# Re-ordering the SSM preparation, buffers and convolution of a two-layer S5, convolution and pooling trunk

**Profile.** One profiled execution on the slowest core, in us unless ns is written; L12 is line 12 of the kernel. 1 busy time (PEld: TensorE's weight loads), 2 busy tenths in 40 slices (PEclk: granted clock), 3 DMA queues, 4 the chain that ended last, 5 costly groups with the idle time before them and its releaser, 6 DMA issues.

```text
span 2051.9 us, 29007 instructions; the slowest of 8 cores (2044.4 to 2051.9 us)
## 1 busy us (share of the span) xinstructions
PE 1946.4 (95%) x10372; PEld 893.2 (44%) x10544; DVE 988.8 (48%) x1437; ACT 630.2 (31%) x1040; POOL 84.9 (4%) x166
## 2 busy tenths in 40 slices
PE   4699999999999999999999979999999999999996
PEld 1245444444444444444444434444444444444443
DVE  6779664444545444422444876444446223233235
ACT  6424762222332103121332258222224110101123
POOL 1001000000000000000000000000000000000000
PEclk9899999999999999999999989999999999999998
DMA  9638741221441133242384864212242220413104
GB/s 234 138 70 158 142 99 21 42 42 21 143 73 31 31 52 74 52 83 33 102 196 92 166 145 82 73 21 42 42 144 42 42 42 7 66 31 52 31 11 164
DMA packets 80171, 160.52 MB, mean 78 GB/s; under 512 B 17696, under 2 KB 50848, under 8 KB 77216
## 3 DMA queue, kind: packets, MB, share of 16 engines
q0 software_dynamic: 22352, 80.19, 23.5%
q1 hardware_dynamic: 55120, 77.41, 12.7%
q10 hardware_dynamic: 2560, 1.05, 0.3%
HBM read 195.68 MB, written 27.39 MB: 109 GB/s over the span
## 4 chain that ended last, share of the span: by engine, by line
PE 89%; ACT 3%; DVE 2%; issue 2%; SPq 2%; DMA 1%; ACTq 1%; DVEq 0%
PE ps L911 85%; PE ps L1068 2%; SPq L697 1%; PE ps L1048 1%; DMA km<-k_mid 1%; ACTq L1297 1%; DVE tmp L1433 1%; ACT sq L1268 1%; DVE tmp L1657 0%; PE ps L1015 0%; PE ps L1019 0%; DMA ud<-stg 0%; PE ps L995 0%; SPq L710 0%; SPq L739 0%
## 5 line engine op out<-in xcount | busy, mean ns | idle before, releaser
L911 PE MATMUL ps<-h,slot 128*128 128x512 bf16 x5255 | 1194.0, 380 | 18.5 <-DVE h L1436 6.9
L911 PEld LDWEIGHTS ps<-h,slot 128*128 128x128 bf16 x5376 | 525.8, 98 | 649.3 <-issue 23.8
L1433 DVE TENSOR_TENSOR actb<-ps,sgf 128x512 bf16<-128x512 f32 x176 | 121.5, 691 | 416.6 <-PE ps L911 396.6
L911 PE MATMUL ps<-actb,slot 128*128 128x512 bf16 x1379 | 304.2, 379 | 1.5
L1415 ACT ACTIVATE sgf<-ps 128x512 f32<-128x512 f32 x176 | 105.0, 597 | 630.3 <-PE ps L911 623.8
L1436 DVE SCALAR_TENSOR_TENSOR acc<-gt,ps 128x512 f32<-128x512 f32 x180 | 123.4, 687 | 238.2 <-PE ps L911 236.4
L1408 ACT ACTIVATE gt<-ps,hb 128x512 f32<-128x512 f32 x192 | 131.0, 687 | 332.8 <-PE ps L911 332.7
L911 PEld LDWEIGHTS ps<-actb,slot 128*128 128x128 bf16 x1408 | 137.8, 98 | 166.1
L1433 DVE TENSOR_TENSOR x<-ps,x 128x512 f32<-128x512 f32 x192 | 130.2, 689 | 134.1 <-PE ps L911 134.1
L854 POOL DMA_DIRECT2D slot<-wts x144 | 76.0, 530 | 1757.8 <-PE ps L911 1589.8
L1268 ACT ACTIVATE sq<-x 128x512 bf16<-128x512 f32 x160 | 94.5, 624 | 116.1 <-DVE x L1436 60.4
(11 more groups left out here) (137 smaller groups left out, 1004.9 us busy)
## 6 DMA issues: line engine op xcount, KB each, us to landing
slot<-wts POOLq DMA_DIRECT2D x150, 512.0 KB, 6.2
x<-xT SPq DMA_DIRECT2D x16, 512.0 KB, 17.1
x<-xT SPq DMA_DIRECT2D x4, 2048.0 KB, 16.4
x_mid<-x SPq DMA_DIRECT2D x4, 2048.0 KB, 8.5
x<-x_mid SPq DMA_DIRECT2D x4, 2048.0 KB, 17.2
outT<-x SPq DMA_DIRECT2D x4, 2048.0 KB, 6.7
uc<-stg SPq DMA_DIRECT2D x64, 64.0 KB, 6.3
hc<-stg SPq DMA_DIRECT2D x32, 128.0 KB, 2.8
```

What stands on the lines that cost most here:

```text
L911: ins = e.matmul(out, lhsT=a, rhs=b, start=k == 0, stop=k == len(pairs) - 1)
L1433: return e.tensor_tensor(out=out, in0=a, in1=b, op=op)
```

**Timings so far.**

- time, median of 3 runs: 2053.72 us (2052.08 to 2054.45)
- profiled execution, its own time: 2053.78 us
- its span, slowest core: 2051.9 us
- spans of the 8 cores: 2044.4 to 2051.9 us
- mean granted TensorE clock: 0.985 to 0.987 of full speed
- TensorE matmul busy: 1946.4 us (95%)
- VectorE busy: 988.8 us (48%)
- ScalarE busy: 630.2 us (31%)
- chain that ended last: TensorE 89%, ScalarE 3%, VectorE 2%, SyncE's queue 2%, DMA 1%

**Computes.**

```python
def hybrid_layer(x, ...):
    h = rms_norm(x, norm1)
    z = h @ w_in                                     # (B, S, 5120)
    u_a, v_b, u_c, gates = ...                       # 512, 1024, 512, 3 x 1024 (sigmoid)
    y_a = s5_mixer(u_a, ...) @ ssm_w_proj            # diagonal complex recurrence, GELU, GLU
    y_b = conv_module(v_b, ...)                      # GLU, causal depthwise conv, layer norm, SiLU, projection
    y_c = pool_mixer(u_c, ...)                       # causal means over 2, 4, 8, 16, projection
    merged = gates[:, :, 0] * y_a + gates[:, :, 1] * y_b + gates[:, :, 2] * y_c
    x = x + merged @ w_out
    h = rms_norm(x, norm2)
    return x + (silu(h @ w_gate) * (h @ w_up)) @ w_down
```

**Patch.** At the start, the squares of the first norm come ahead of most of the SSM preparation; for the first block VectorE makes three of the eight squares; a projection of layer 0 waits for each normalised tile by itself; the first weight loads wait for other pieces of x. The four u projections are interleaved anew with `prep` and `turns`; the last block's u rows are issued half by SyncE and half by ScalarE, and the tables are read after them. The in-chunk matrices get a place of their own (`KM`, shared with `WPR`), and are read as soon as the last input matrices of `prep` are transposed and the layer's norm is applied, instead of after the last `st1`. The convolution's third block moves ahead of the recurrence's end; its sums lie where the input matrices were, and other buffers move for it.

```diff
@@ -180,8 +179,6 @@
                 yield whats
                 if i == 8 and pt < 3:
                     put("st1", l, pt + 1)
-                    if pt == 2:
-                        put("km_in", l)
                     state["sums"] = pt + 2
                 if i > 3:
                     step(state["rots"])
...
@@ -212,38 +209,36 @@
             def finish(b):
                 put("stat", 0, b)
                 put("apply", 0, b)
-            step(g0, 6)
-            step(ra)
             squares(0)
-            step(g0, 2)
             finish(0)
             squares(1)
-            step(g0, 2)
             finish(1)
-            drain(block("u", l, 0))
             squares(2)
-            step(g0, 2)
+            ub = block("u", l, 0)
+            step(ub, 2)
+            finish(2)
+            step(ub, 2)
+            squares(3)
+            step(g0, 3)
             ub = block("u", l, 1)
             step(ub, 2)
-            finish(2)
-            drain(ub)
-            squares(3)
-            step(g0, 2)
+            finish(3)
+            step(g0, 5)
+            step(ub, 2)
+            put("pt_in", l)
             ub = block("u", l, 2)
             step(ub, 2)
-            finish(3)
-            put("pt_in", l)
-            step(ra)
-            drain(ub)
-            step(ra)
             step(g0, 2)
+            step(ra, 3)
+            step(ub, 2)
+            step(g0, 3)
+            ub = block("u", l, 3)
+            step(ub, 2)
+            step(ra, 2)
+            step(g0, 2)
+            step(ub, 2)
             drain(ra)
             want_tabs(l)
-            step(g0, 2)
-            ub = block("u", l, 3)
-            step(ub, 2)
-            step(g0, 2)
-            drain(ub)
             step(g0, 2)
             put("uc_pad", l)
...
@@ -263,13 +258,15 @@
                 step(g0)
                 step(sc, 2)
                 want_tabs(l)
-                if k == 6:
+                if k == 3:
                     drain(g0)
                     put("hc_pad", l)
                     hc_held[0] = False
                     for what in hc:
                         put(*what)
                     hc.clear()
+                if k == 9:
+                    put("km_in", l)
             for whats in blocks("p", l, (2, 3)):
                 for what in whats:
...
@@ -308,6 +306,10 @@
         while state["sums"] < 4:
             step(sc)
         for whats in conv(l, 1):
+            for what in whats:
+                put(*what)
+            step(sc, 2)
+        for whats in conv(l, 2):
             for what in whats:
                 put(*what)
...
@@ -338,11 +340,10 @@
         put("g_in", l, 3)
         put("pool", l, 3)
         put("ln_apply", l, 1)
-        drain(conv(l, 2))
+        drain(conv(l, 3))
         put("ln_sum", l, 2)
         put("glu", l, 0)
         put("glu", l, 1)
-        drain(conv(l, 3))
         put("ln_sum", l, 3)
         put("fold_scale", l)
...
@@ -515,7 +516,7 @@
     UC = at("uc", [16, 2, 258], BF16, o_rd)
     PO = at("po", [4, NB, 512], BF16, o_rd)
     ACTB = at("actb", [NB, 8, 512], BF16, o_ra)
-    CV = [at("cv%d" % i, [4, 512], F32, o) for i, o in enumerate((o_rb, o_rb + 8192, o_x, o_x + 8192))]
+    CV = [at("cv%d" % i, [4, 512], F32, o) for i, o in enumerate((o_rb, o_x + 32768, o_rc + 9216, o_x))]
     WC = at("wc", [16, 2, 9, 16], BF16, o_rc)
     W1 = at("w1", [16, 2, 128], BF16, o_rc + 9216)
     ZT = at("zt", [8, 128], BF16, o_rc)
@@ -527,8 +528,8 @@
     GR = at("gr", [32, 256], BF16, o_x)
     TAB = [at("tab%d" % i, [2, 4, 256], F32, o_x + 16384 + 8192 * i) for i in range(2)]
     YB = at("yb", [4, 2048], BF16, o_x + 16384)
-    KM = at("km", [8, 4, 128], BF16, o_rc + 9216)
-    WPR = at("wpr", [4, 1024], BF16, o_x + 32768)
+    KM = at("km", [8, 4, 128], BF16, o_rb + 8192)
+    WPR = at("wpr", [4, 1024], BF16, o_rb + 8192)
     TG = [at("tg%d" % i, [512], F32, o_x + 40960 + 2048 * i) for i in range(3)]
     LT = [at("lt0", [2, 512], F32, o_x + 40960), at("lt1", [2, 512], F32, o_x + 47104)]
     WGRF = at("wgrf", [4, 128], F32, o_x + 45056)
@@ -540,9 +541,9 @@
     EDGE = at("edge", [4, 4, 2, 2], F32, o_x + 63488 + 1792)
     assert NPT * 64 <= 1792
     ACC = [at("acc%d" % i, [3, 512], F32, o_x + 8192 * i) for i in range(2)]
-    GT = [at("gt%d" % i, [512], F32, o_rb + 2048 * i) for i in range(8)]
-
-    ACCE = [at("acce%d" % i, [3, 512], F32, o_rc + 8192 * i) for i in range(2)]
+    GT = [at("gt%d" % i, [512], F32, (o_x + 24576 if i > 3 else o_rb) + 2048 * i) for i in range(8)]
+
+    ACCE = [at("acce", [3, 512], F32, o_rc), ACC[1]]
 
     STG = [at("stg%d" % i, [4, 512], BF16, o_x + o) for i, o in enumerate((0, 4096, 32768, 36864, 8192, 12288, 40960))]
...
@@ -640,7 +641,7 @@
 
     def u_landed(e, l, b):
 
-        for name in "uv"[:1 + l]:
+        for name in "uv"[:1 + (l or b == 3)]:
             e.wait_ge(ds("%s%d_%d" % (name, l, b)).sem, ds("%s%d_%d" % (name, l, b)).at())
 
...
@@ -692,7 +693,7 @@
             t = ds("u%d_%d" % (l, b))
             e.wait_ge(A.sem, A.at("u", l, b, 3))
             for gg in range(8):
-                for h in range(l, 2):
+                for h in range(l or b == 3, 2):
                     to, of = u_row(b, gg, h)
                     e.dma_start(out=to, in_=of).then_inc(t.sem, t.tick())
 
...
@@ -760,7 +761,8 @@
 
         def km_in(l):
             t = ds("km")
-            e.wait_ge(P.sem, P.at("st1", l, 3))
+            e.wait_ge(V.sem, V.at("apply", 2 * l, 3))
+            e.wait_ge(P.sem, P.at("in_mats", l, 3, 1))
             e.wait_ge(ds("k_out").sem, ds("k_out").at(l))
             e.dma_start(out=KM[:, :], in_=s_k[:, :]).then_inc(t.sem, t.tick(l))
 
...
@@ -837,9 +839,9 @@
         def x_first():
             for n in range(NSLOT):
                 t = ds("slot%d" % n)
-                if n % 2 == 0:
-                    b = (0, 1, 3)[n // 2]
-                    e.wait_ge(ds("x%d_3" % b).sem, ds("x%d_3" % b).at(0))
+                x = {0: "x0_1", 1: "x0_3", 2: "x1_3", 4: "x3_3"}.get(n)
+                if x:
+                    e.wait_ge(ds(x).sem, ds(x).at(0))
                 e.dma_start(out=slot(n)[:, :], in_=d_w[LOADS[n][0], LOADS[n][1]]).then_inc(t.sem, t.tick(n))
 
         def k_zero():
...
@@ -918,7 +920,11 @@
                 e.wait_ge(*read_out(had))
             if n == 0 and b == 0:
                 e.wait_ge(V.sem, V.at("ones"))
-            e.wait_ge(A.sem, A.at("square", n, b, 7))
+            if (n, b) == (0, 0):
+                e.wait_ge(V.sem, V.at("square", n, b))
+                e.wait_ge(A.sem, A.at("square", n, b, 4))
+            else:
+                e.wait_ge(A.sem, A.at("square", n, b, 7))
             chain(ps[:, i], [(ONESB[:, :], SQ[:, kt]) for kt in range(KT)]).then_inc(P.sem, P.tick("stat", n, b))
 
         def proj(key, n, m, b, h_of=None, slot_new=False):
...
@@ -928,11 +934,15 @@
                 e.wait_ge(*read_out(had))
             if slot_new:
                 e.wait_ge(*slot_in(n))
-            if h_of is not None:
+            if h_of and h_of > 0:
                 e.wait_ge(V.sem, V.at("apply", h_of, b))
             w = slot(n)
-            chain(ps[:, i], [(w[:, (m * 8 + kt) * 128:(m * 8 + kt + 1) * 128], H[:, b, kt]) for kt in range(KT)]
-                  ).then_inc(P.sem, P.tick(*key))
+            for kt in range(KT):
+                if h_of == 0:
+                    e.wait_ge(V.sem, V.at("apply", 0, b, kt))
+                t = e.matmul(ps[:, i], lhsT=w[:, (m * 8 + kt) * 128:(m * 8 + kt + 1) * 128], rhs=H[:, b, kt], start=kt == 0,
+                             stop=kt == KT - 1)
+            t.then_inc(P.sem, P.tick(*key))
 
         def u(l, b, m):
             proj(("u", l, b, m), slot_no(l, "u", m // 2), m % 2, b, 2 * l if m == 0 else None, b == 0 and m % 2 == 0)
...
@@ -1257,6 +1267,8 @@
                          func=AF.Identity).then_inc(A.sem, A.tick("k1", l, h))
 
         def square(n, b, kt):
+            if (n, b) == (0, 0) and kt > 4:
+                return
             if kt == 0:
                 had = prev_stat(n, b)
                 if had:
...
@@ -1288,7 +1300,7 @@
             e.activation(out=STG[b][:, m], in_=ps[:, bank("u", l, b, m)], func=AF.Identity).then_inc(A.sem, A.tick("u", l, b, m))
 
         def u_rows(l, b):
-            if l == 0:
+            if l == 0 and b < 3:
                 return
             t = ds("v%d_%d" % (l, b))
             e.wait_ge(A.sem, A.at("u", l, b, 3))
...
@@ -1342,8 +1354,11 @@
             if m == 0:
                 if b == 0:
                     e.wait_ge(ds("k_out").sem, ds("k_out").at(l))
-                for pt in (2 * b - 4, 2 * b - 3):
-                    if b > 1:
+                if b == 1:
+                    e.wait_ge(ds("stg2").sem, ds("stg2").at("c", l, 2))
+                    e.wait_ge(ds("stg3").sem, ds("stg3").at("p", l, 3))
+                for pt in range(2):
+                    if b == 3:
                         e.wait_ge(ds("g_out%d" % pt).sem, ds("g_out%d" % pt).at(l))
```

(10 more changed lines are left out.)

**After the run.** New time over old: 1.0115, so slower.

The kernel with the change takes 2075.12 us (median of 4 runs, 2074.45 to 2084.15) against 2054.06 us before: ratio 1.0115, 95% interval 1.0086 to 1.0143. It is slower by about 21 us where 23 us of gain were forecast. Some executions, above all of the experiments, ran slower on one die at a lower granted clock; the ratios leave those out and are the figures to read.

A forecast was written before the change was run, and what follows sets the result against it. TensorE, busy 95% of the span, was taken as the bound, so only its idle and lower-clock time could be won. Terms 11 + 4 + 11 - 3 = 23 us gave 2031 us, range 2018 to 2044 us.

The forecast's parts named there:

- counting 11 us for the u rows: Layer 0's last block: tables behind the rows and split queues win 11 of TensorE's 12.8 us wait.
- The queue split: Last block's u rows, half on ScalarE's queue: with tables put behind them, 6.6 + 5.3 us leave the path.
- The early squares: First norm: squaring ahead of the preparation's ScalarE work, three squares on VectorE, wins about 4 of 31.1 us.
- The in-chunk matrices: Layer 1: early read, third block as filler, removes 9.5 us wait and 4.4 us clock loss; 11 of 13.9 us.
- The third convolution block: Behind the recurrence: the block no longer fills TensorE where ScalarE's evictions are dense; about 3 us lost, an estimate.
- The other side of the forecast: Later preparation lengthens layer 0's recurrence, third block's evictions hold TensorE's banks in both layers: 2062 us; slower given 0.04.

**Why the prediction was wrong.**

The main cause: the change re-ordered the start of layer 0, and that order alone makes the kernel slower. With only this order put back, the changed kernel went from 1.0115 to 0.9987 of the time before; with only this order taken over, the kernel before went to 1.0178. Half of it is the place of the SSM preparation: moved back into VectorE's gaps behind the squares, with all else as changed, it brought the ratio from 1.0115 to 1.0049, about 14 us of 2054. The other half lies in the new interleaving of u projections, angle steps and tables, which was not taken apart further.

- **The step that failed: counting 11 us for the u rows, with only 1 or 2 us off for the preparation's move.** The forecast took the last wait ahead of the recurrence, TensorE's 12.8 us for the u rows, and removed the queue time behind it. The wait did go to nothing, but the first product with the rows began at 104.3 instead of 105.7 us. TensorE now waited 10.5 us and 9.2 us, ahead of the rows, for powers (`bp`) that VectorE made late. In the first 57 us VectorE has to wait for the norms' factors in either order; before, the preparation filled the gaps (37.9 us busy), now it did not (25.3 us). The forecast read what ended TensorE's wait last, and did not ask which work of VectorE would become the next last.
- **What it cost stands behind the first product.** From there to the recurrence's end it took 119.3 us on core 4 against 103.9. Five of the preparation's eight `wc` steps, about 2.2 us each, now stood between the scans instead of one, some 9 us more. VectorE also waited 7.8 us, against 0.8, for the convolution's rows, whose DMA stood on SyncE's queue behind the preparation's last stores. With the old order put back it took 104.3 us; with the preparation alone moved into the gaps the first product began at 98.7 us, that wait was gone, five `wc` steps still stood there, and it took 114.1 us.
- **The queue split made one of the new waits.** Eight row issues occupied ScalarE from 83.7 to 90.3 us, an angle step stood behind them, and the second wait of 9.2 us hung on it. With all rows on SyncE's queue this wait was 3.2 us, a wait of 3.6 us for the rows appeared, and the time stayed the same (1.0110). The Trainium skill (DMA: Bandwidth & Descriptors, "Issuing engines are not separate DMA queues") says that issuing from several engines saves only the sequencer's time, "usually small relative to the DMA itself". For one issue the trace agrees: 0.8 us (6.57 us for eight) beside a landing of 5.0 us, the median of the u rows of both layers before. Eight in a row, ahead of work that others waited for, were not small.
- **The early squares: earlier as forecast, and of no use.** Counted at 4 us. The first sum of squares came 5.1 us earlier (16.2 against 21.3 us), and the fourth norm ended 9.1 us earlier; the preparation behind it then set the pace.
- **The in-chunk matrices: borne out, though not run alone.** Counted at 11 us, for a wait of 9.5 us and 4.4 us at the lower clock, less what the recurrence gives back. The wait is gone with the change and was still there (7.5 us) with the new start alone. From the end of `fold`, a step late in layer 0's mixers, to the end of the kernel, core 4 won 8.0 us with the change (1789.0 to 1781.0), 10.8 us with the old start put back, and 11.0 us with the preparation alone moved back into the gaps. These figures hold the third block and the buffers in layer 1 as well.
- **The third convolution block: neutral; the moved buffers: not.** The block was counted at a loss of 3 us; with it put back the ratio was 1.0112, not told apart from 1.0115. The buffer of the second block now waits for the pooling rows' DMA: on core 4 its evictions waited 10 to 12 us and TensorE 4 to 6 us behind them in layer 0. With the old start put back, seven cores waited 10.1 to 11.3 us there and took 60.6 to 63.2 us from the recurrence's end to `fold`, and core 3 waited 7.6 us and took 55.3 us; in the kernel before, without this wait, all eight took 53.3 to 55.1 us. So some 7 us go with this wait on most cores, about as much as the 8.1 us by which the first product then came earlier. No run puts the buffer alone back.
- **The other side of the forecast named the mechanism and under-sized it.** It said that later preparation on VectorE would lengthen layer 0's recurrence by what the rows win, and that evictions would wait for buffers, giving 2062 us. The rows won 1.4 us, and the recurrence became 15.4 us longer. It ended 14.0 us later, another 7.6 us were lost from there to `fold`, and 8.0 us came back after it: core 4, with an unchanged mean clock, was 13.6 us slower. The measured 21 us are those of the slowest core, which had the lower clock as well.

On that last part: in every run of the changed kernel some cores had a mean granted clock of 0.970 to 0.975, the others up to 0.988. Stretch 155 to 230 us of the changed kernel, core 3 and then core 4 (TensorE, weight loads, VectorE, ScalarE, GpSimd busy, then granted clock, DMA share, GB/s):

```profile
155.00:230.00 75.00, 74.12 (x598) 31.61 (x600) 63.88 (x74) 25.27 (x44) 5.80 (x11) 0.81 0.69 130
```

```profile
155.00:230.00 75.00, 65.55 (x636) 30.00 (x634) 64.63 (x75) 24.76 (x43) 6.33 (x12) 0.95 0.71 135
```

Core 3 was busy nearly throughout at 0.81, and had passed fewer matmuls. With the start put back, all eight cores of the profiled execution had a mean of 0.989 to 0.993. Why only part of the cores fell is open.

**What to carry to other kernels.**

Before work is moved out of the way of a first result, look at what fills the gaps of the engine that does it: idle time while inputs arrive is a cheap place for preparation that a later chain needs. When a wait is removed, list for every engine what stands in its queue ahead of the same point and behind it, and ask which of it ends last next. DMA issues placed on a compute engine are instructions in that engine's order, and cost what stands behind them.

**What the runs showed of the hardware.**

In the stretch at a granted clock of 0.81, sixteen matmuls of 128x512 took 4.36 us against 3.62 us at 1.00 (ratio 0.83). This is neither of the two levels, 1.2 and 2.4 GHz, and it held through stretches in which TensorE was 99% busy. The Trainium skill (TensorE: Matmul & The Clock Gate, "Seeing it yourself") tells of a limiter at 13/16 of the clock, 81%; the level in the rows agrees with it. It also says that the limiter takes a whole die and holds it while the load lasts; here core 1 of the same die was at 1.00 from 200 to 220 us, while core 3 stayed at 0.81, both busy all the time.
